# A Griffin-style decoder block on 8 cores: VectorE's convolution work of a block issued in two pieces instead of one

## The chip, the cores and the metric

The kernel runs on the 8 cores of one Trainium2 chip. Each core has its own TensorE (PE), VectorE (DVE), ScalarE (ACT), GpSimd (POOL) and DMA queues; no core talks to another. A core computes one half (1024 tokens) of one of four sequences. The metric is the device time in microseconds of the slowest core.

## The reference, cut to what matters

One layer of a hybrid decoder. What the change touches is the causal depthwise convolution of width 4 over the 3072 channels `xBC`, followed by SiLU. It stands between the input projection and the state-space mixer; the sliding-window attention is computed in the same stretch of the kernel.

```python
u = rmsnorm(h, g_mix[i])
proj = u @ w_in[i]
q, k, v, z, xbc, dt_raw, g_a, g_s = jnp.split(proj, offsets, axis=-1)
...
attn = sliding_window_sink_attention(q, k, v, sinks[i])   # window 128, 16 heads
...
xbc = jax.nn.silu(causal_depthwise_conv(xbc, conv_w[i], conv_b[i]))
xs, bm, cm = jnp.split(xbc, [D_INNER, D_INNER + SSM_GROUPS * D_STATE], axis=-1)
...
y = ssd_chunked(xh, dt, a_neg, bm, cm)
merged = jax.nn.sigmoid(g_a) * out_a + jax.nn.sigmoid(g_s) * out_s
h = h + merged @ w_o[i]
h = h + (jax.nn.silu(f @ w_gate[i]) * (f @ w_up[i])) @ w_down[i]
```

After that come the per-layer embedding and a final norm. None of it is touched.

## The kernel before, in words

Every engine has its own instruction stream, written out by hand. All of them walk through the same list of units, `TICKS`, and what belongs to a unit is issued in the order of that engine's loop body. The first `X0` = 32 units are projections for attention. Then come the convolution blocks: 44 blocks of 128 channels, each of two units `("x", a, b)`, where `a` is the block and `b` = 0 or 1 the half of its 1024 tokens. Units are counted from `X0` here, so block `a` has the units 2a and 2a + 1. The first 20 blocks are of the sequence's other half (they give the incoming state), the last 24 are of this core's own tokens.

For a convolution block the engines do this:

- PE projects 512 tokens per unit (`early_proj`, L609: 16 matmuls).
- ACT copies each half out of PSUM (`evac`, L1088). In the second unit it applies the first of the four taps, with the bias (`first_tap`, L1094), and then the tanh of the block before (`tanh_half`, L1101). SiLU is written as x(1 + tanh x) with halved weights.
- DVE adds the other three taps over all 1024 tokens (`taps`, L1413, three instructions, each waiting for the one before it) and makes the gate product (1 + tanh)·x of the block before (`silu`, L1433). Both stand at the end of the second unit.
- POOL copies the three columns that reach into the next block of tokens (L1824, L1828) and issues the weight loads (L1737). `pre` and `cacc` have `NB` = 3 buffers; `evac` of block n waits for the gate product of block n - 3, and so does POOL's copy.

Between the projections PE has small work, and DVE serves it:

- Attention, 32 groups: scores into a PSUM pair (L698, L702), row maxima on DVE (`maxima`, L1442 to L1444), exponentials on ACT (`exps`, L1110), probabilities turned on PE (L712) three units after the scores and copied by ACT (L1119), times V (L724) five units after, normed on DVE (`normed`, L1456 to L1458), outputs turned (L732). The scores wait for the exponentials of the group before. They stand in units 1, 3, ..., 13, then at 16, 19, 23, ... 49, then in every second unit from 52 to 80.
- The incoming state, 32 steps in units 15 to 22, 23 to 30, 33 to 40 and 43 to 50: PE turns 128 tokens (L681, L682), DVE scales and copies them (L1598, L1600), PE adds them to the state one unit later (L689). The first turn of a group waits for a gate product (`SILU_OF`): that of block 5 in unit 15, block 9 in unit 23, block 14 in unit 33 and block 19 in unit 43.
- The step sizes: in unit 2 a chain of seven small sums on DVE (L1570, L1571), after which ACT takes an exponential (L1215) ahead of `exps`. In units 60, 63, 66 and 69 DVE splits exponents (L1474 to L1481) that PE made (L741).

The turned tokens, turned probabilities, values and turned outputs share two PSUM banks in turn (`paux`, a `Banks` ring): a claim waits until the use two before it has been read. In unit 16 the values' bank is the one from which DVE copies that unit's tokens, and in unit 22 the turned outputs' bank is again that of the unit's own tokens.

In DVE's loop body a unit's work stands in this order: step sizes, exponent split, state copies, `normed`, `maxima`, and last the convolution.

Of the kernel before, what the change touches and what calls it, by code (L numbers as in the profile page):

```python
# [147 lines left out]
def build(NT):  # L148
# [33 lines left out]
    with st:  # L182
# [12 lines left out]
        def C(name, a=None, b=None):  # L195
            o, w = CST[name]
            if a is None:
                return cst[:, o:o + w]
            return cst[:, o + a:o + b]
# [299 lines left out]
        NCB = len(CONVB)  # L499
# [59 lines left out]
        with nc.Block() as block:  # L559
# [781 lines left out]
            def _(e):  # L1341
                step = Count(s_dve)

                def chain(ins):

                    step.up(ins)
                    e.wait_ge(s_dve, step.n)
# [57 lines left out]
                    e.wait_ge(s_paux, paux.filled(rkey))  # L1405
                    e.tensor_tensor(out=r2[:, 0:ncols], in0=paux.bank(rkey)[:, 0:ncols], in1=sinv, op=ALU.mult).then_inc(s_paux_dve, 1)

                def taps(n):
                    blk = CONVB[n][1]
                    s = n % NB  # L1410
                    e.wait_ge(s_tap, n + 1)
                    for j in range(1, 4):
                        ins = e.scalar_tensor_tensor(out=cacc[s], in0=pre[s][:, j:j + TK], scalar=C("convw", blk * 4 + j, blk * 4 + j + 1), in1=cacc[s], op0=ALU.mult, op1=ALU.add)  # L1413
                        if j < 3:
                            chain(ins)
                        else:
                            ins.then_inc(s_conv, 1)

                def silu(n):

                    tag, blk = CONVB[n]
                    if tag == "p":
                        dst = XBX_p[blk // 4 % 2][:, blk % 4, :] if blk < 16 else XBB_p[:, blk % 2, :]
                    else:
                        dst = XBX[:, blk, :] if blk < 16 else XBB[:, blk - 16, :]
                    e.wait_ge(s_th, n + 1)
                    if tag == "p" and blk >= 18:
                        e.wait_ge(s_paux, paux.filled(("s1", (blk - 18) * NT + NT - 1)))
                    elif tag == "p" and 8 <= blk < 16:
                        e.wait_ge(s_paux, paux.filled(("s1", (blk // 4 - 2) * NT + NT - 1)))  # L1430
                    elif tag == "m" and 8 <= blk < 16:
                        e.wait_ge(s_paux, paux.filled(("s1", 4 * NT - 1)))
                    e.scalar_tensor_tensor(out=dst, in0=pre[n % NB][:, 3:3 + TK], scalar=1.0, in1=cacc[n % NB], op0=ALU.add, op1=ALU.mult).then_inc(s_silu, 1)  # L1433
# [109 lines left out]
                for t in range(NTK):  # L1543
                    what, a, b = TICKS[t]
# [44 lines left out]
                    if t in S1_TICK:  # L1589
                        g, c = S1_TICK[t]  # L1590
                        n = g * NT + c
# [15 lines left out]
                    if t in SC_TICK:  # L1607
                        maxima(SC_TICK[t])
                    if what == "x" and b == NG - 1:
                        taps(a)  # L1610
                        if a >= 1:
                            silu(a - 1)
                silu(NCB - 1)
                e.drain().then_inc(s_end["dve"], 1)
                e.wait_ge(s_paux, paux.filled(("at", NT - 1)))
# [112 lines left out]
            def _(e):  # L1728
# [28 lines left out]
                def rope_sum(u, dst):  # L1757
                    r = ROPE[u]
                    _, r1, r2 = scr[r % 2]
                    ncols = dst.shape[1]  # L1760
                    e.wait_ge(s_pacc_dve, pacc.freed(u))
                    e.wait_ge(s_paux_dve, paux.freed(("rot", r)))
                    e.tensor_tensor(out=dst, in0=r1[:, 0:ncols], in1=r2[:, 0:ncols], op=ALU.add).then_inc(s_rope, 1)
# [300 lines left out]
```

## Time and profile before

| | us |
|---|---|
| median of 3 runs | 2356.91 (2355.7 to 2482.35) |
| the profiled execution | 2354.59 |
| its span, slowest core (core 5) | 2353.0 |
| spans of the 8 cores | 2346.0 to 2353.0 |
| PE busy | 2249.0 (96%) |
| DVE busy | 1029.7 (44%) |
| ACT busy | 655.5 (28%) |
| POOL busy | 570.8 (24%) |

The page is of one profiled execution, on its slowest core. Busy time is a share of the whole span; a wait is the idle time in front of an instruction, put down to what released it. The span is the time from the first to the last instruction, so the execution's own time is 1.6 us more. The convolution blocks lie between about 171 and 590 us of the span; behind them come the state-space mixer (its last turned outputs at 786 us), the merge, the feed-forward part and the end.

### The profile page before, as it was taken

How to read it: one execution, taken by the hardware profiler on the slowest of the kernel's cores; microseconds unless marked ns; L12 is line 12 of the kernel's file. 1: busy time of each engine (PE TensorE's matmuls, PEld its weight loads, DVE VectorE, ACT ScalarE, POOL GpSimd, SP SyncE). 2: the span in 40 equal slices, each digit the busy share in tenths (PEclk: the TensorE clock that was granted, in tenths of full speed). 3: DMA queues.
4: the chain of work that ended last, by engine and by line, in shares of the span. 5: the costliest groups of instructions: out<-in, count | busy, mean ns of one | idle time of the engine just before them, and what ended most of it. 6: DMA issues, size and time to landing. Idle time of an engine off the chain costs nothing.

```text
span 2353.0 us, 33972 instructions; the slowest of 8 cores (2346.0 to 2353.0 us)
## 1 busy us (share of the span) xinstructions
PE 2249.0 (96%) x12110; PEld 1067.3 (45%) x12110; DVE 1029.7 (44%) x1558; ACT 655.5 (28%) x1122; POOL 570.8 (24%) x630
## 2 busy tenths in 40 slices
PE   4899899989999999999999999999999999999996
PEld 2454445444455444444444444444444444444442
DVE  4457788788898321111133332322322322324535
ACT  3446555666677301010012000000000000002433
POOL 0130000010686311111133222022021021124665
PEclk8999999999999999999999999999999999999998
DMA  9634242433123444434394273433344333464503
GB/s 247 168 70 69 39 64 47 73 51 58 28 51 60 70 76 79 82 71 80 70 222 85 41 130 72 85 75 73 72 82 80 72 72 75 76 119 72 90 10 134
DMA packets 33939, 193.64 MB, mean 82 GB/s; under 512 B 3696, under 2 KB 5104, under 8 KB 13680
## 3 DMA queue, kind: packets, MB, share of 16 engines
q0 software_dynamic: 23360, 154.94, 37.4%
q1 hardware_dynamic: 10416, 36.54, 4.7%
q8 instruction: 102, 1.67, 0.3%
q14 instruction: 61, 0.50, 0.1%
HBM read 338.00 MB, written 8.39 MB: 147 GB/s over the span
## 4 chain that ended last, share of the span: by engine, by line
PE 86%; DVE 5%; ACT 3%; issue 3%; DMA 1%; POOL 1%; DVEq 0%; SPq 0%; ACTq 0%; POOLq 0%
PE pb L601 52%; PE pb L985 13%; PE pb L609 13%; PE pb L778 2%; DVE arena L1413 1%; ACT arena L1110 1%; DMA arena<-xr 1%; DVE arena L1505 1%; PE pb L646 1%; PE pair L698 1%; DVE arena L1521 1%; PE pb L1008 1%; DVE arena L1433 0%; PE pair L702 0%; PE pb L712 0%
## 5 line engine op out<-in xcount | busy, mean ns | idle before, releaser
L601 PE MATMUL pb<-arena 128*128 128x512 bf16 x5632 | 1224.4, 379 | 3.2 <-DVEq L552 2.2
L601 PEld LDWEIGHTS pb<-arena 128*128 128x128 bf16 x5632 | 551.3, 98 | 670.3 <-issue 8.9
L609 PE MATMUL pb<-arena 128*128 128x512 bf16 (+1 forms) x1760 | 397.8, 381 | 0.0
L985 PE MATMUL pb<-arena 128*128 128x512 bf16 x1408 | 305.0, 379 | 6.7 <-DVE arena L1698 6.7
L1311 ACT ACTIVATE arena<-pb 128x512 f32<-128x512 f32 x88 | 52.3, 597 | 787.6 <-DVE pb L1677 787.6
L609 PEld LDWEIGHTS pb<-arena 128*128 128x128 bf16 x1760 | 167.3, 99 | 193.3 <-issue 14.1
L1660 DVE TENSOR_TENSOR arena<-pb,arena 128x512 f32<-128x512 f32 x224 | 154.7, 690 | 228.5 <-PE pb L985 152.3
L985 PEld LDWEIGHTS pb<-arena 128*128 128x128 bf16 x1408 | 137.4, 98 | 174.6 <-issue 10.1
L1677 DVE TENSOR_TENSOR pb<-pb,arena 128x512 f32<-128x512 f32 x120 | 83.8, 699 | 284.6 <-PE pb L601 270.1
L1413 DVE SCALAR_TENSOR_TENSOR arena<-arena 128x1024 f32<-128x1024 f32 x132 | 172.2, 1304 | 27.6 <-ACT arena L1094 18.1
L1698 DVE TENSOR_TENSOR arena<-pb,arena 128x512 bf16<-128x512 f32 x88 | 60.9, 692 | 244.4 <-PE pb L601 244.4
L1927 POOL TENSOR_TENSOR arena<-arena 128x512 f32<-128x512 f32 x88 | 111.0, 1262 | 231.6 <-ACT arena L1311 231.6
L1910 POOL TENSOR_TENSOR arena<-arena 128x512 f32<-128x512 f32 x88 | 111.4, 1266 | 78.9 <-ACT arena L1286 78.0
L1270 ACT ACTIVATE arena<-pb 128x512 f32<-128x512 f32 x64 | 38.2, 597 | 327.3 <-PE pb L601 327.3
L778 PE MATMUL pb<-arena 128*128 128x512 bf16 x512 | 115.7, 379 | 1.1 <-issue 0.5
L1286 ACT ACTIVATE arena<-arena 128x512 f32<-128x512 f32 x96 | 60.2, 628 | 159.0 <-DVE arena L1660 158.8
L1651 DVE TENSOR_TENSOR arena<-pb,arena 128x512 f32<-128x512 f32 x32 | 22.1, 692 | 179.8 <-PE pb L601 179.8
L1737 POOL DMA_DIRECT2D arena<-w_in x52 | 28.8, 555 | 266.3 <-PE pb L609 121.1
L1088 ACT ACTIVATE arena<-pb 128x512 f32<-128x512 f32 x88 | 52.8, 600 | 138.0 <-PE pb L609 138.0
L1644 DVE TENSOR_TENSOR arena<-pb,arena 128x512 f32<-128x512 f32 x32 | 22.1, 691 | 133.5 <-PE pb L601 133.5
L778 PEld LDWEIGHTS pb<-arena 128*128 128x128 bf16 x512 | 48.3, 98 | 55.3 <-issue 2.2
L1737 POOL DMA_DIRECT2D arena<-w_up x22 | 11.7, 532 | 227.5 <-PE pb L985 119.0
(219 smaller groups left out, 1909.1 us busy)
## 6 DMA issues: line engine op xcount, KB each, us to landing
arena<-w_in POOLq DMA_DIRECT2D x52, 1024.0 KB, 10.0
arena<-w_gate POOLq DMA_DIRECT2D x22, 1024.0 KB, 8.9
arena<-w_up POOLq DMA_DIRECT2D x22, 1024.0 KB, 8.9
arena<-w_down POOLq DMA_DIRECT2D x20, 1024.0 KB, 8.8
arena<-xr SPq DMA_DIRECT2D x8, 1024.0 KB, 18.6
arena<-xpr SPq DMA_DIRECT2D x8, 1024.0 KB, 5.3
arena<-w_ssd_br POOLq DMA_DIRECT2D x8, 1024.0 KB, 9.4
arena<-w_o POOLq DMA_DIRECT2D x8, 1024.0 KB, 12.9
```

The costliest lines, as they stand in the source:

```text
L601: ins = e.matmul(out=bk[:, 0:MW], lhsT=wb[:, k, cb * 128:(cb + 1) * 128], rhs=src[:, k, tg * MW:(tg + 1) * MW], start=(k == 0), stop=(k == ...
L609: ins = e.matmul(out=bk[:, 0:b - a], lhsT=wb[:, k, cb * 128:(cb + 1) * 128], rhs=src[:, k, a:b], start=(k == 0), stop=(k == KC - 1))
L778: ins = e.matmul(out=bk, lhsT=UT[:, k, cs], rhs=w[:, k], start=(k == 0), stop=(k == KC - 1))
L985: ins = e.matmul(out=bk[:, 0:MW], lhsT=wdn[cp][0][:, k, cb * 128:(cb + 1) * 128], rhs=ACTT[:, ring + k, tg * MW:(tg + 1) * MW], start=(k = ...
L1088: e.activation(out=pre[n % NB][:, 3 + tg * MW:3 + (tg + 1) * MW], in_=pacc.bank(key)[:, 0:MW], func=AF.Copy).then_inc(s_pacc_act, 1)
L1286: e.activation(out=sq[i % 2], in_=H[:, m, tg * MW:(tg + 1) * MW], func=AF.Square, scale=D ** -0.5).then_inc(s_hq, 1)
L1413: ins = e.scalar_tensor_tensor(out=cacc[s], in0=pre[s][:, j:j + TK], scalar=C("convw", blk * 4 + j, blk * 4 + j + 1), in1=cacc[s], op0=ALU ...
L1660: e.tensor_tensor(out=hv, in0=acc.bank(key)[:, 0:MW], in1=hv, op=ALU.add).then_inc(s_acc_dve, 1)
L1677: e.tensor_tensor(out=bk, in0=bk, in1=rsH[:, tg, :], op=ALU.mult).then_inc(s_gn, 1)
L1698: e.tensor_tensor(out=ACTT[:, ring + pp * 2 + cb, tg * MW:(tg + 1) * MW], in0=acc.bank(key)[:, 0:MW], in1=sgf[cb][tg], op=ALU.mult).then_i ...
L1910: e.tensor_tensor(out=ssum[:, tg, :], in0=ssum[:, tg, :], in1=sq[i % 2], op=ALU.add).then_inc(s_hs, 1)
L1927: e.tensor_tensor(out=sgf[cb][tg], in0=sgf[cb][tg], in1=rsH[:, tg, :], op=ALU.mult).then_inc(s_sr, 1)
```

## The change

The three taps of DVE are issued in two pieces, and the gate product moves with the second. In unit 2a + 1 (second unit of block a) DVE now issues two taps of block a. In unit 2a + 2, the first of the next block, and behind all else that the unit has on DVE, it issues the third tap of block a and the gate product of block a - 1. After the last unit the third tap of the last block and the last two gate products follow. No instruction is added or removed; PE, ACT, POOL and SP keep their order.

```diff
-                def taps(n):
+                def taps(n, j0, j1):
                     blk = CONVB[n][1]
                     s = n % NB
                     e.wait_ge(s_tap, n + 1)
-                    for j in range(1, 4):
+                    for j in range(j0, j1):
                         ins = e.scalar_tensor_tensor(out=cacc[s], in0=pre[s][:, j:j + TK], scalar=C("convw", blk * 4 + j, blk * 4 + j + 1), in1=cacc[s], op0=ALU.mult, op1=ALU.add)
                         if j < 3:
                             chain(ins)
...
                     if t in SC_TICK:
                         maxima(SC_TICK[t])
                     if what == "x" and b == NG - 1:
-                        taps(a)
+                        taps(a, 1, 3)
+                    if what == "x" and b == 0:
                         if a >= 1:
-                            silu(a - 1)
+                            taps(a - 1, 3, 4)
+                        if a >= 2:
+                            silu(a - 2)
+                taps(NCB - 1, 3, 4)
+                silu(NCB - 2)
                 silu(NCB - 1)
```

On DVE, from block 0's taps in unit 1 to block 1's in unit 3 (L1570, L1571 and L1574 are the step sizes, L1442 to L1444 the maxima), before:

```order
L1413 SCALAR_TENSOR_TENSOR arena<-arena 128x1024 x3
L1570 TENSOR_TENSOR arena<-arena 128x32 x7
L1571 TENSOR_TENSOR arena<-arena 128x256
L1574 TENSOR_TENSOR arena<-arena 128x256
L1442 TENSOR_REDUCE arena<-pair 128x4
L1443 SCALAR_TENSOR_TENSOR arena<-arena 128x4
L1444 TENSOR_TENSOR arena<-arena 128x4
```

and of the change:

```order
L1413 SCALAR_TENSOR_TENSOR arena<-arena 128x1024 x2
L1570 TENSOR_TENSOR arena<-arena 128x32 x7
L1571 TENSOR_TENSOR arena<-arena 128x256
L1413 SCALAR_TENSOR_TENSOR arena<-arena 128x1024
L1574 TENSOR_TENSOR arena<-arena 128x256
L1442 TENSOR_REDUCE arena<-pair 128x4
L1443 SCALAR_TENSOR_TENSOR arena<-arena 128x4
L1444 TENSOR_TENSOR arena<-arena 128x4
```

The third tap has moved behind the sums and ahead of the last step-size product.

On DVE, from block 6's taps in unit 13 to the first state copies of unit 16 (L1456 to L1458 are `normed`, L1598 and L1600 the state copies), before:

```order
L1413 SCALAR_TENSOR_TENSOR arena<-arena 128x1024 x3
L1433 SCALAR_TENSOR_TENSOR arena<-arena 128x1024
L1456 TENSOR_TENSOR arena<-pb,arena 128x4
L1457 RECIPROCAL arena<-arena 128x4
L1458 TENSOR_TENSOR arena<-pb,arena 128x2x2x64
L1598 TENSOR_TENSOR arena<-pb,arena 128x512
L1600 COPY arena<-pb 128x128
L1413 SCALAR_TENSOR_TENSOR arena<-arena 128x1024 x3
L1433 SCALAR_TENSOR_TENSOR arena<-arena 128x1024
L1598 TENSOR_TENSOR arena<-pb,arena 128x512
```

and of the change:

```order
L1413 SCALAR_TENSOR_TENSOR arena<-arena 128x1024 x2
L1456 TENSOR_TENSOR arena<-pb,arena 128x4
L1457 RECIPROCAL arena<-arena 128x4
L1458 TENSOR_TENSOR arena<-pb,arena 128x2x2x64
L1413 SCALAR_TENSOR_TENSOR arena<-arena 128x1024
L1433 SCALAR_TENSOR_TENSOR arena<-arena 128x1024
L1598 TENSOR_TENSOR arena<-pb,arena 128x512
L1600 COPY arena<-pb 128x128
L1413 SCALAR_TENSOR_TENSOR arena<-arena 128x1024 x2
L1598 TENSOR_TENSOR arena<-pb,arena 128x512
```

`normed` of unit 14 now stands ahead of block 6's third tap and block 5's gate product, and the state copies of unit 16 stand directly behind two taps of block 7.

On DVE, from `normed` of unit 21 to the end of unit 23's first state step, with block 10's taps (L1604 keeps the group's state), before:

```order
L1458 TENSOR_TENSOR arena<-pb,arena 128x2x2x64
L1413 SCALAR_TENSOR_TENSOR arena<-arena 128x1024 x3
L1433 SCALAR_TENSOR_TENSOR arena<-arena 128x1024
L1598 TENSOR_TENSOR arena<-pb,arena 128x512
L1600 COPY arena<-pb 128x128
L1598 TENSOR_TENSOR arena<-pb,arena 128x512
L1600 COPY arena<-pb 128x128
L1604 TENSOR_SCALAR arena<-pb,arena 128x512
```

and of the change:

```order
L1458 TENSOR_TENSOR arena<-pb,arena 128x2x2x64
L1413 SCALAR_TENSOR_TENSOR arena<-arena 128x1024 x2
L1598 TENSOR_TENSOR arena<-pb,arena 128x512
L1600 COPY arena<-pb 128x128
L1413 SCALAR_TENSOR_TENSOR arena<-arena 128x1024
L1433 SCALAR_TENSOR_TENSOR arena<-arena 128x1024
L1598 TENSOR_TENSOR arena<-pb,arena 128x512
L1600 COPY arena<-pb 128x128
L1604 TENSOR_SCALAR arena<-pb,arena 128x512
```

The state copies of unit 22 have moved ahead of block 10's third tap and block 9's gate product; those of unit 23 stand behind them as before.

## Rows read from the trace of the kernel before

**Rows 1.** The page, part 1: busy time, share, instructions of each engine.
```profile
PE 2249.0 (96%) x12110; PEld 1067.3 (45%) x12110; DVE 1029.7 (44%) x1558; ACT 655.5 (28%) x1122; POOL 570.8 (24%) x630
```

**Rows 2.** Stretch: us; busy (x) of PE, PEld, DVE, ACT, POOL; PEclk, DMA, GB/s.
```profile
180.00:610.00 430.00, 399.52 (x2653) 196.98 (x2651) 342.17 (x487) 254.61 (x416) 37.90 (x111) 0.98 0.34 57
```

**Rows 3.** Waits of PE, 180 to 610 us: us in total, times, longest.
```profile
PE pair L698 <- ACT arena L1110: 10.2, 10, 3.4
...
PE pb L724 <- DVE arena L1476: 3.8, 2, 1.9
PE pb L732 <- DVE arena L1600: 3.2, 1, 3.2
...
PE pb L724 <- DVE arena L1600: 2.7, 1, 2.7
PE pb L689 <- DVE arena L1600: 1.5, 4, 0.9
PE pb L732 <- DVE arena L1458: 0.6, 1, 0.6
```

**Rows 4.** Timeline, blocks 0 and 1: start, busy us, engine, line, operation [idle].
```profile
179.18 1.23 DVE L1442 TENSOR_REDUCE arena<-pair 128x4 f32<-128x1024 f32 x1 [3.80 <-PE pair L702]
...
180.89 4.06 DVE L1413 SCALAR_TENSOR_TENSOR arena<-arena 128x1024 f32<-128x1024 f32 x3
...
184.87 1.96 DVE L1570 TENSOR_TENSOR arena<-arena 128x32 f32<-128x32 f32 x7
...
189.47 1.01 PE L698 MATMUL pair<-arena 128*128 128x512 bf16 x2 [3.39 <-ACT arena L1110]
...
190.96 4.45 PE L609 MATMUL pb<-arena 128*128 128x512 bf16 x10
```

**Rows 5.** Timeline, unit 14 into unit 15 (blocks 6 and 7).
```profile
241.15 1.22 DVE L1433 SCALAR_TENSOR_TENSOR arena<-arena 128x1024 bf16<-128x1024 f32 x1
...
242.83 0.42 DVE L1458 TENSOR_TENSOR arena<-pb,arena 128x256 bf16<-128x256 f32 x1
...
243.25 0.39 PE L681 MATMUL pb<-arena 128*128 128x128 bf16 x4
```

**Rows 6.** Timeline, block 7's taps and the wait in unit 16.
```profile
245.55 4.06 DVE L1413 SCALAR_TENSOR_TENSOR arena<-arena 128x1024 f32<-128x1024 f32 x3 [0.92 <-ACT arena L1094]
...
250.66 0.68 DVE L1598 TENSOR_TENSOR arena<-pb,arena 128x512 bf16<-128x512 bf16 x1
...
251.62 0.40 PE L724 MATMUL pb<-arena 128*128 128x65 bf16 x8 [2.67 <-DVE arena L1600]
...
251.86 3.62 PE L609 MATMUL pb<-arena 128*128 128x512 bf16 x16
```

**Rows 7.** Timeline, block 10's taps and the wait in unit 22.
```profile
275.56 4.05 DVE L1413 SCALAR_TENSOR_TENSOR arena<-arena 128x1024 f32<-128x1024 f32 x3
...
280.66 0.68 DVE L1598 TENSOR_TENSOR arena<-pb,arena 128x512 bf16<-128x512 bf16 x1
...
281.62 1.01 PE L732 MATMUL pb<-arena 128*128 128x128 bf16 x8 [3.21 <-DVE arena L1600]
...
282.43 6.17 PE L609 MATMUL pb<-arena 128*128 128x512 bf16 x16
```

**Rows 8.** Timeline, units 32 and 33.
```profile
331.69 1.22 DVE L1433 SCALAR_TENSOR_TENSOR arena<-arena 128x1024 bf16<-128x1024 f32 x1
...
333.17 0.38 PE L681 MATMUL pb<-arena 128*128 128x128 bf16 x4 [0.24 <-DVE arena L1433]
```

**Rows 9.** Timeline, unit 60.
```profile
461.12 1.13 PE L741 MATMUL pb<-arena 128*128 128x128 f32 x8 [1.43 <-ACT arena L1119]
...
462.82 0.68 DVE L1474 CAST arena<-pb 128x512 bf16<-128x512 f32 x1
```

**Rows 10.** Timeline, a block of the late stretch with scores in its first unit.
```profile
526.56 0.39 PE L702 MATMUL pair<-arena 64*128 64x256 bf16 x4
...
532.45 1.04 ACT L1101 ACTIVATE arena<-arena 128x1024 f32<-128x1024 f32 x1
```

## The prediction, written before the change was run

> **What bounds the kernel now.** The page first: PE is busy for 2249.0 of 2353.0 us [rows 1], so time can only come out of PE's gaps and out of matmuls at the lower clock. DVE does not bound the whole, and the question is where PE waits for it. The busy time by stretch confines it: the convolution blocks, 180 to 610 us, have PE busy for 399.5 of 430 us at a granted clock of 0.98, and DVE for 342.2, or 80% [rows 2]. Thirty microseconds of gaps are all that a new order of DVE can work on here. The waits say whom PE waits for [rows 3]: the scores for the exponentials 10.2 us in 10 waits, the longest 3.4; claims of a shared bank for DVE's state copies (L1600) 3.2 and 2.7; the state step for the same copies 1.5 in four; the turned outputs for `normed` 0.6; the values for the exponent split 3.8. The timeline then shows what DVE was doing at that moment. In both large bank waits it was in three taps and a gate product, 4.06 + 1.22 us back to back, that stood ahead of a copy PE was waiting for [rows 5 to 7].
>
> **The change, part by part.** No work is added: 44 times, a third tap (4.06 / 3 = 1.35 us, rows 4) and a gate product (1.22 us, rows 5) move behind the next unit's small DVE work. What was behind a run of 5.3 us is now behind 2.7 us, and in exchange the gate product is up to one unit late. No DMA is issued or moved, and SP's queue is not passed. On POOL the copy into the next buffer waits for the gate product of three blocks before, and weight loads are queued behind it; both are needed units later, so I cost this at nothing. If that cover were gone, PE would wait for weights at L609, which it does nowhere in the waits.
>
> 1. *Unit 2.* The sums start at 184.87, as soon as the taps from 180.89 are done; they release the exponential on ACT, then `exps`, then the scores at 189.47, which waited 3.39 us [rows 4]. The sums come 1.35 us earlier and everything behind follows: 1.35. After the 3.39 us the next ten projection matmuls took 4.45 us [rows 4], 0.44 each, the level of 1.2 GHz, where sixteen take 3.62 us, 0.23 each, at 2.4 GHz [rows 6]. Ten at the upper level would be 2.3 us, so 2.1 was lost, and about 0.4 in the scores. The remaining wait is 2.05 us. A wait of 2.67 us was followed by sixteen matmuls in 3.62 us [rows 6]: the clock held. 2.05 is less, so I take the whole 2.5 as won. Bounds 0 and 2.5. Together **3.85**.
>
> 2. *Unit 16.* Two taps from 245.55 end at 248.25; the copies (0.68 at 250.66, with L1600 0.96 in all up to the release at 251.62, rows 6) end at about 249.3. PE was ready at 251.62 - 2.67 = 248.95. The wait shrinks to 0.35: **2.3**.
>
> 3. *Unit 22.* By the order alone, the copies that started at 280.66 start at 275.56 + 2.7 = 278.26, 2.4 us earlier, and the wait of 3.21 becomes 0.8 [rows 7]. But PE arrives earlier by point 2, and DVE, which through unit 16 to 22 has little slack, does not quite follow; carrying both forward with the durations of these rows leaves 1.2 us of wait. I take 2.0; bounds 1.0 and 2.4. The clock fell here too: sixteen matmuls in 6.17 us [rows 7] against 3.62, 2.55 lost. With 1.2 us of wait it should hold. Together **4.55**.
>
> 4. *Small waits.* L689 1.5 us, and 0.6 of the turned outputs for `normed` [rows 3]. Copies and `normed` come 2.6 us earlier relative to the taps. I take **1.8** of 2.1.
>
> 5. *What gets later.* The turn in unit 15 needs block 5's gate product. `normed` now stands ahead of it and takes 243.25 - 242.37 = 0.9 us (the end of L1458, 242.83 + 0.42, less the end of the gate product, 241.15 + 1.22), so it ends at about 243.3 plus the pause for the values, 243.6, and the turn issued at 243.25 waits until 243.8 [rows 5]: **-0.5**. Unit 33 is the same case with less room: there the gate product ended at 332.91 and the turn already waited 0.24 [rows 8]; a `normed` of unit 32 goes in front, +0.95, of which about 0.3 returns since the bank of the next claim is free earlier: **-0.65**. Units 23 and 43 have no `normed` or maxima in the unit before.
>
> 6. *Exponent split in units 60 and 66.* It could start when L741 ends, 461.12 + 1.13 = 462.25, but started at 462.82, behind the gate product [rows 9]. ACT's rows, its next copy and the next scores hang on it: 2 x 0.4 = **0.8**. The other two splits (the 3.8 us of L724 in rows 3) waited for PE and stay.
>
> 7. *The other waits of scores* (10.2 - 3.4 us, rows 3) are ACT's own chain of copy, tap, tanh and exponentials, and stay. The end of the stretch stays: its last taps and both gate products come in the old order.
>
> Sum: 3.85 + 2.3 + 4.55 + 1.8 - 1.15 + 0.8 = 12.15 us. From the profiled execution's 2354.59 that is 2342.4. The undisturbed runs, 2355.7 and the median 2356.91, are 1.1 and 2.3 us above it, so I forecast **2345 us**. All of the gain arises ahead of 610 us and nothing behind it waits for a clock time, so it should reach the end.
>
> One rule speaks against points 1 and 3. Around the waits of units 16 and 22 PE does transposes. The Trainium skill (TensorE: Matmul & The Clock Gate, Part 4: PE-mode transpose) says that matmuls in transpose mode do not count for the clock as other PE work does. By it the gap that counts in unit 22 would be longer than the wait, the clock would fall all the same, and the sum would be 9.6 instead of 12.15. The trace does not bear it out: the 2.67 us wait of unit 16 also followed transposes.
>
> **The rivals.**
>
> *The clock falls anyway* in units 2 and 22, since the remaining waits are not nil. For: both places fell before, and 2.05 us is a gap. Against: unit 16. Gain 12.15 - 2.5 - 2.55 = 7.1: 2350. Chance 0.13.
>
> *The waits only move.* DVE is 80% busy in the stretch, more where state steps and maxima meet. If its load and not its bursts makes PE wait, what is won at one claim is lost at the next, or at the turns of point 5. For: three of the four L689 waits share 1.5 - 0.9 = 0.6 us [rows 3], as where two engines run level. Against: PE has no wait at all for DVE between units 3 and 15, with the same taps and more attention. Gain 0 to 3: 2355. Chance 0.10.
>
> *Slower: the third tap holds up ACT.* In units 52 to 80 scores stand in the first unit, so maxima (180.89 - 179.18 = 1.7 us, rows 4) now go ahead of the third tap; ACT's tanh waits for that tap, and the exponentials, which already delay the next scores, stand behind the tanh. Scores ended at 526.95, so the tap ends at 526.95 + 0.1 + 1.7 + 1.35 = 530.1, and the tanh ran at 532.45 [rows 10]: 2.35 us of room. It decides from the point where the tap comes 2.35 us later than this. One further tap length in each of 15 such blocks would be +20 us, less the 12: 2365. For: it is the only chain in which every block pays. Against: the room. Chance 0.06.
>
> **How the numbers follow.** The forecast's own case, 2340 to 2349, has 0.67; the three rivals 0.13, 0.10 and 0.06; 0.04 for what is not seen here. The lower end adds the unclaimed parts of points 3 to 5 (0.4 + 0.3 + 1.15) and a median that lies as near as 1.1 us to the profile, 2341, and leaves a few for a clock fall that I have not counted: 2337. The upper end takes in the second rival, 2357. Range **2337 to 2357**. A measurement of this kernel can tell about 2% from no change, 47 us; all gaps and clock loss of the stretch together are under 40. So faster by over 2% 0.03, within 2% 0.95, slower 0.02.
>
> **What would show it.** In the profile after: DVE's busy time unchanged at about 1030 us; L732 and L724 waiting for L1600 under 1.5 us together, L689 for L1600 near nil; the longest wait of the scores near 2 us instead of 3.4; sixteen matmuls in 3.6 us behind units 2 and 22; the turns L681 waiting for L1433 about 1.4 us in two waits (0.5, and 0.24 + 0.65); the mixer starting some 12 us earlier. Wrong would be: waits of ACT's L1101 for L1413 in many blocks; scores waiting longer than 0.5 us in each block from unit 52; or a new large wait at a turn with the clock down behind it.

## The result: 10.5 us less, 0.9956 of the time before

| | before | after |
|---|---|---|
| median of 6 runs each, us | 2356.42 (2355.7 to 2482.35) | 2345.9 (2345.0 to 2698.07) |
| ratio, 95% interval | | 0.9956 (0.9945 to 0.9967) |
| profiled execution, us | 2354.59 | 2345.38 |
| spans of the 8 cores, us | 2346.0 to 2353.0 | 2339.1 to 2342.9 |

The forecast was 2345 us in a range of 2337 to 2357, within 2% of the time before. (The high ends of the ranges of runs are executions in which one die ran at a lower clock; the comparisons leave them out.) The total came out close, but it is a sum of terms of which some were too large and some too small, and one loss was not in it at all. The table below shows which.

The page after, part 1 (compare [rows 1]): the busy time of every engine is what it was to within 1%, so what was removed is gaps and matmuls at the lower clock, not work.

```profile
PE 2245.9 (96%) x12110; PEld 1066.7 (46%) x12110; DVE 1028.8 (44%) x1558; ACT 655.5 (28%) x1122; POOL 575.1 (25%) x630
```

The waits of PE after, 180 to 610 us, core 3 (us in total, times, longest; compare [rows 3]):

```profile
PE pair L698 <- ACT arena L1110: 8.2, 10, 2.3
PE pb L724 <- DVE arena L1476: 4.2, 2, 2.3
PE pb L749 <- DVE arena L1523: 4.0, 1, 4.0
PE pb L741 <- ACT arena L1119: 2.9, 2, 1.4
PE pb L681 <- DVE arena L1433: 1.6, 2, 1.2
PE pb L732 <- DVE arena L1600: 1.1, 1, 1.1
```

Against [rows 3]: L724 and L689 no longer wait for the copies of L1600 (2.7 and 1.5 us gone), L732 waits 1.1 instead of 3.2, the scores' longest wait is 2.3 instead of 3.4. In exchange L681 waits for the gate product, 1.6 in two waits, and L724's waits for the exponent split grew from 3.8 to 4.2.

**A ruler for the stage.** The spans of the cores differ by several us outside this stage, so small terms are read inside it. The table gives the time from one block's first tap (ACT's L1094, one for each block) to the next block's, from the timelines of all 8 cores. It is the same on all cores to 0.02 us, save where a clock level is in it; there the smallest and largest stand beside the median. "Best" is the last kernel of the experiments. Steps that are the same everywhere are left out. The two columns before and after, like that of "best", are of one execution each.

| step to block | before | after | best |
|---|---|---|---|
| 1 | 11.77 | 10.71 | 8.63 |
| 2 | 10.02 (9.98 to 11.57) | 10.30 (10.22 to 10.32) | 8.22 |
| 8 | 13.75 (12.06 to 13.75) | 9.87 | 9.87 |
| 10 | 9.46 | 9.21 | 9.21 |
| 11 | 13.94 (13.88 to 15.51) | 10.29 | 9.89 |
| 13, 15, 24, 26 together | 37.69 | 34.77 | 34.80 |
| 17 | 9.88 | 10.39 | 8.99 |
| 30 and 33 together | 23.26 | 22.36 | 22.37 |
| 35 | 12.29 | 13.94 (13.78 to 13.96) | 12.29 |
| all 43 steps | 411.3 (411.1 to 412.6) | 401.1 (400.8 to 401.3) | 393.6 (393.5 to 393.7) |

Of the 10.5 us that the runs show, 10.2 lie here. Behind the stage nothing was won: from the last block's first tap to the end it is 1760.5 us before and 1761.6 after (medians of the cores in the two profiled executions; the cores lie 2.4 us apart). The other kernels below take 1761.6 to 1763.4 there, so some 1 us may be given back behind the stage; no run settles it.

### The profile page after: what moved, and what is told of

Read it like the earlier page. It is cut to its first block, busy times and chain, and to the rows that moved or that the text cites. A ratio compares the mean times of both kernels' runs of the same rounds, so it can differ in the third digit from the quotient of the medians.

```text
span 2342.9 us, 34016 instructions; the slowest of 8 cores (2339.1 to 2342.9 us)
## 1 busy us (share of the span) xinstructions
PE 2245.9 (96%) x12110; PEld 1066.7 (46%) x12110; DVE 1028.8 (44%) x1558; ACT 655.5 (28%) x1122; POOL 575.1 (25%) x630
## 3 DMA queue, kind: packets, MB, share of 16 engines
q8 instruction: 101, 1.65, 0.3%
## 4 chain that ended last, share of the span: by engine, by line
PE 88%; DVE 5%; ACT 3%; issue 2%; DMA 1%; POOL 1%; DVEq 0%; SPq 0%; ACTq 0%; POOLq 0%
PE pb L601 52%; PE pb L609 14%; PE pb L985 13%; PE pb L778 2%; DMA arena<-xr 1%; ACT arena L1110 1%; DVE arena L1413 1%; DVE arena L1505 1%; PE pair L698 1%; PE pb L646 1%; DVE arena L1521 1%; PE pb L1008 1%; PE pair L702 0%; PE pb L712 0%; ACT arena L1101 0%
```

## Where the change won, and where it lost

Timeline of PE after, core 3 (start us, busy us, engine, line, operation, [idle before <- releaser]). First the two places of [rows 6] and [rows 7]:

```profile
248.31 0.41 PE L724 MATMUL pb<-arena 128*128 128x65 bf16 x8
248.55 3.62 PE L609 MATMUL pb<-arena 128*128 128x512 bf16 x16
...
274.04 0.61 PE L712 MATMUL pb<-arena 128*128 128x128 bf16 x8
275.75 0.61 PE L732 MATMUL pb<-arena 128*128 128x128 bf16 x8 [1.10 <-DVE arena L1600]
276.19 3.62 PE L609 MATMUL pb<-arena 128*128 128x512 bf16 x16
```

The wait of unit 16 is gone, that of unit 22 is 1.10, and behind both sixteen matmuls take 3.62 us, 0.23 each, the level of 2.4 GHz. In unit 22 they had taken 6.17 on core 5, and 4.5 to 4.6 on the other seven. Behind the scores of [rows 4], which still wait 2.34 us, the clock did fall once more (16 matmuls in 4.8 to 5.3 us; the first 6 of them, here, in 2.74, or 0.46 each):

```profile
189.55 0.59 PE L698 MATMUL pair<-arena 128*128 128x512 bf16 x2 [2.34 <-ACT arena L1110]
...
190.62 2.74 PE L609 MATMUL pb<-arena 128*128 128x512 bf16 x6
```

The loss that nobody had forecast, unit 69. First the kernel before (timeline of all engines, core 3), then the change (core 3):

```profile
498.79 4.06 DVE L1413 SCALAR_TENSOR_TENSOR arena<-arena 128x1024 f32<-128x1024 f32 x3 [0.87 <-ACT arena L1094]
...
505.50 0.16 DVE L1444 TENSOR_TENSOR arena<-arena 128x4 f32<-128x4 f32 x1
505.54 1.05 PE L741 MATMUL pb<-arena 128*128 128x128 f32 x8
```

```profile
491.57 2.66 DVE L1413 SCALAR_TENSOR_TENSOR arena<-arena 128x1024 f32<-128x1024 f32 x2
494.48 1.23 DVE L1442 TENSOR_REDUCE arena<-pair 128x4 f32<-128x1024 f32 x1 [0.24 <-DVE arena L1413]
...
496.19 1.29 DVE L1413 SCALAR_TENSOR_TENSOR arena<-arena 128x1024 f32<-128x1024 f32 x1
...
496.92 1.05 PE L741 MATMUL pb<-arena 128*128 128x128 f32 x8
...
497.39 1.22 DVE L1433 SCALAR_TENSOR_TENSOR arena<-arena 128x1024 bf16<-128x1024 f32 x1
...
498.52 0.69 DVE L1474 CAST arena<-pb 128x512 bf16<-128x512 f32 x1
...
500.74 0.60 PE L724 MATMUL pb<-arena 128*128 128x65 bf16 x8 [2.31 <-DVE arena L1476]
...
501.15 5.08 PE L609 MATMUL pb<-arena 128*128 128x512 bf16 x16
```

L741 is done at 496.92 + 1.05 = 497.97, and the split (L1474) could start. It starts at 498.52, 0.55 later, behind the third tap and the gate product (where DVE is free, it starts 0.11 after L741's end, see the late blocks below). What stands between the start of block 33's taps and the split is as long as before (6.95 us, against 505.66 - 498.79 = 6.87), but it starts later: before, DVE had been idle for 0.87 us ahead of these taps, which began 7.8 us ahead of L741's end; now they come behind block 32's third tap and a gate product and begin 6.4 us ahead of it. L724 therefore waits 2.31 us instead of 1.89 [rows 3], and with that the clock falls on all 8 cores: 1.65 us for a wait that grew by 0.42.

## The experiments

Each kernel is the changed one with two tables put into it: FIRST(n), how many of block n's three taps stand behind its own second unit, and EARLY(n), whether the gate product of block n-1 stands right behind them there:

```diff
-                        taps(a, 1, 3)
-                    if what == "x" and b == 0:
-                        if a >= 1:
-                            taps(a - 1, 3, 4)
-                        if a >= 2:
-                            silu(a - 2)
+                        if FIRST(a):
+                            taps(a, 1, 1 + FIRST(a))
+                        if EARLY(a) and a >= 1:
+                            silu(a - 1)
+                    if what == "x" and b == 0 and a >= 1:
+                        if FIRST(a - 1) < 3:
+                            taps(a - 1, 1 + FIRST(a - 1), 4)
+                        if not EARLY(a - 1) and a >= 2:
+                            silu(a - 2)
```

The kernel before is FIRST 3, EARLY true for all; the change is 2 and false. The edit of each experiment is given as its two tables. The theory throughout: the gains are local, a wait of PE shrinks by what no longer stands ahead of the instruction that it waits for, and the clock behind it holds if the wait is short. The rivals: waits only move; the clock falls whatever is done; a later tap holds up ACT.

**Only the product moved.**

```diff
+FIRST = lambda n: 3
+EARLY = lambda n: False
```

> All three taps stay in the block's second unit; only the gate product of the block before moves one unit later. Theory 1 (PE waits for small DVE work that stands behind one long run of conv instructions; what counts is the run's length): the run is 4.06 us instead of 5.3 or 2.7, so the wait of the values in unit 16 goes from 2.67 to about 1.4, that of the turned outputs in unit 22 from 3.21 to about 2.0 with the clock up behind it, the four small waits of L689 and the 0.6 of unit 51 go, unit 2 keeps its 3.4 us, unit 69 stays at 1.9, the exponent splits of units 60 and 66 give 0.9, units 15 and 33 cost 0.9. In all 6 to 8 us less than before: about 2349.5. Rival (DVE's load makes PE wait, and waits only move): under 3 us. Rival (only the split of the taps matters): nothing, 2356.

Median 2349.45 us, ratio 0.9966 (0.9944 to 0.9989). The stage is 403.8 us, 7.5 less than before, so of the 10.2 the product alone brings three quarters. Block 0 gains nothing from it (11.77, as before: no gate product stands ahead of unit 2's sums). Steps 13, 15, 24, 26, 30 and 33 are those of the full change to 0.03 us, step 17 loses 0.39, and steps 8 and 11 (medians 10.93 and 12.12) gain 2.8 and 1.8 of their 3.9 and 3.7. In unit 22 the wait is 2.08 us, and behind it the clock held on four cores (step 11 11.3 us) and fell on four (13.0). And step 35 is 12.29: the loss in unit 69 comes with the third tap, not with the product. The total came out as theory 1 had it (2349.5), and both rivals are out: more than 3 us were gained, and the split of the taps is not the only thing that matters.

**Block 33 left whole.**

```diff
+FIRST = lambda n: 3 if n == 33 else 2
+EARLY = lambda n: n == 33
```

> The changed kernel, but block 33 in the old way: its three taps and block 32's product in unit 67. Theory 1: in unit 68 only the maxima remain, the exponent split of unit 69 starts when PE has made its operand, the values wait 1.9 instead of 2.3 us and the clock does not fall, so the step from block 34's to block 35's first tap goes from 13.9 back to 12.3 us and nothing else changes: 1.6 us less than the changed kernel, about 2344.3. Rival (the 1.6 us are POOL's or the DMA's, or a shift of all later blocks): the step stays at 13.9 or the loss turns up in another block.

A miss. Median 2345.2 us, ratio 0.9957 (0.9942 to 0.9972), and step 35 is still 13.8 on seven cores and 12.59 on one, where the clock held after the same wait. That the step stays was the sign of the rival (POOL, the DMA or a shift of later blocks), but it is not the rival's cause. The timeline of DVE and PE on core 7 shows why:

```profile
488.29 1.28 DVE L1415 SCALAR_TENSOR_TENSOR arena<-arena 128x1024 f32<-128x1024 f32 x1
...
489.49 1.31 DVE L1435 SCALAR_TENSOR_TENSOR arena<-arena 128x1024 bf16<-128x1024 f32 x1
...
491.60 4.05 DVE L1415 SCALAR_TENSOR_TENSOR arena<-arena 128x1024 f32<-128x1024 f32 x3
...
496.97 1.05 PE L741 MATMUL pb<-arena 128*128 128x128 f32 x8
...
498.41 0.69 DVE L1476 CAST arena<-pb 128x512 bf16<-128x512 f32 x1
...
500.64 0.57 PE L724 MATMUL pb<-arena 128*128 128x65 bf16 x8 [2.17 <-DVE arena L1478]
```

Block 33 has its three taps together again, but the third tap and a gate product from the blocks ahead still come at 488.29, in the unit before, and push the taps of block 33 to 491.60. The split is late again, by 498.41 - 498.02 = 0.39 us, and the wait is 2.17. The theory named the wrong block: with block 33 whole, it is block 32's late third tap, 1.2 us, that is longer than the room of some 0.9 us. A run further down tries blocks 32 and 33 together.

**The change in block 0 alone.**

```diff
+FIRST = lambda n: 2 if n == 0 else 3
+EARLY = lambda n: n != 0
```

> Only block 0's third tap is moved behind unit 2's sums; all other blocks in the old way. Theory 1: the scores' wait in unit 3 is 2.3 instead of 3.4 us, first tap of block 1 1.1 us earlier, and by how much the clock recovers another 0 to 1.2; everything behind it as before: 1 to 2.3 us less than before, about 2355. If gains of one place are lost at the next (waits only move), the waits of units 16 and 22 grow and the gain is gone by block 11.

Median 2355.24 us, ratio 1.0006 (0.9995 to 1.0017): nothing won, a miss. What had been named as the sign of waits that only move, a gain gone by block 11, nearly came (0.1 to 0.5 us of it were left there on seven cores): step 1 gained its 1.05 us, and step 8 lost 0.35 us on the five cores whose clock had already fallen in unit 16, and 2.04 on the three where it had held (these had gained 2.3 in steps 1 and 2). The rest went in steps 2, 11 and 33. In unit 16 the timelines of the two kernels say how. DVE, then PE, in the experiment (core 1):

```profile
245.75 1.28 DVE L1415 SCALAR_TENSOR_TENSOR arena<-arena 128x1024 f32<-128x1024 f32 x1 [0.92 <-ACT arena L1094]
247.49 2.67 DVE L1415 SCALAR_TENSOR_TENSOR arena<-arena 128x1024 f32<-128x1024 f32 x2 [0.46 <-DVE arena L1415]
```

```profile
252.17 0.40 PE L724 MATMUL pb<-arena 128*128 128x65 bf16 x8 [3.02 <-DVE arena L1602]
252.41 5.30 PE L609 MATMUL pb<-arena 128*128 128x512 bf16 x16
```

In the kernel before the three taps run without a gap [rows 6]. Here DVE stands still for 0.46 us between the first and the second, though the work is the same and in the same order, and PE waits 3.02 us instead of 2.67. The clock then falls on all 8 cores, where before it had fallen on five and held on three. A second such shift makes step 33 12.02 instead of 11.66. So it is not DVE's load that takes the gain back, but this pause, and the clock behind it. Where such a pause stands follows from the position in DVE's instruction stream (see the end).

**The change in blocks 7 and 10 alone.**

```diff
+FIRST = lambda n: 2 if n in (7, 10) else 3
+EARLY = lambda n: n not in (7, 10)
```

> Only blocks 7 and 10 are split (third tap and the preceding product one unit later), all other blocks in the old way. Theory 1 (gains are local and add): block 7 to 8 takes 9.5 instead of 12.1 to 13.8 us, block 10 to 11 10.3 to 10.6 instead of 14 to 15.5, the rest as before: 6.5 to 8 us less than before, about 2349. Rival (load): less than half of that, with longer waits at L689 or L681 in units 17 to 24.

Two executions, 2348.62 and 2350.08 us, are too few for a ratio. The stage is 404.1 us on the median core, 7.2 less than before. Step 8 is 9.87, as with the full change, step 11 is 10.48. Two blocks of 44 carry seven tenths of the gain, and of longer waits in units 17 to 24 there is one of L689, 0.3 us (step 10 is 0.2 longer). Local gains, not a smoother load: the rival by which waits only move is out for these two blocks. Small gains did move, as block 0 alone showed.

**Late blocks: the product alone; the others as in the change.**

```diff
+FIRST = lambda n: 3 if n >= 32 else 2
+EARLY = lambda n: False
```

> The change, except that blocks 32 and 33 take all three taps behind their own second unit and move only the product. Question: why the split in unit 69 cost 1.6 us in the change and still did with block 33 whole. Theory 1: the third tap of block 32, issued one unit later, stands ahead of block 33's taps on VectorE and pushes them, the maxima and the split behind them; without it the split waits for TensorE's L741 again, the wait ahead of L724 in unit 69 is 1.9 us instead of 2.3, the clock holds, and the step from block 34 to 35 is 12.3 us instead of 13.9, the other steps as in the change: stage some 1.6 us shorter than the change's (399.5). Theory 2: the product that is moved into the next unit is what pushes the split: the step stays at 13.8 to 14.

The edit keeps the taps together in all blocks from 32 on, not in 32 and 33 alone; the later ones come behind unit 69, and every other step is the change's to 0.05 us. One execution, 2342.9 us. Step 35 is 12.29 on all 8 cores, the stage 399.4 (399.3 to 399.5), 1.7 less than the change. In the timeline (core 0) the split waits for L741 again and not for DVE's own queue, L724 waits 1.89, and the clock holds:

```profile
498.23 0.69 DVE L1476 CAST arena<-pb 128x512 bf16<-128x512 f32 x1 [0.89 <-PE pb L741]
...
500.46 0.40 PE L724 MATMUL pb<-arena 128*128 128x65 bf16 x8 [1.89 <-DVE arena L1478]
...
500.70 3.62 PE L609 MATMUL pb<-arena 128*128 128x512 bf16 x16
```

So the late third taps of blocks 32 and 33 are the cause of the loss in unit 69, and block 32's alone is enough for most of it (block 33 left whole, above); theory 2, the product, is out.

**Block 0: one tap ahead of the sums, and none.**

```diff
+FIRST = lambda n: 1 if n == 0 else 2
+EARLY = lambda n: False
```

> The change, except that only one tap of block 0 stands ahead of the sums in unit 2, and two taps and the product come a unit later. Theory 1 (the scores of unit 2 wait for VectorE's taps ahead of the sums, by 1.33 us for each tap): the wait ahead of L698 falls from 2.3 to 1.0 us, and the 16 matmuls behind it take 3.6 instead of 5.0 to 5.3 us because the clock does not fall: 2.3 to 3.0 us less than the change in the steps to blocks 1 and 2. Theory 2 (the clock falls here whatever the wait, since TensorE comes out of a stretch at the low level): the wait falls by 1.33, the 16 matmuls keep 5 us or more, and the gain is 1.3 us.

```diff
+FIRST = lambda n: 0 if n == 0 else 2
+EARLY = lambda n: False
```

> The change, except that no tap of block 0 stands ahead of the sums in unit 2: all three and the product come a unit later. Theory 1: the scores' wait of unit 2 is gone (under 0.3 us) and the 16 matmuls behind it take 3.6 us: 3.3 to 4.2 us less than the change in the steps to blocks 1 and 2. Theory 2 (the wait has a second cause behind the taps, such as ScalarE's exponentials of the unit): a wait of 1 us or so stays, and the gain is that of one tap alone, 2.3 to 3.0 us.

Each of the two kernels has one execution, 2341.44 and 2339.71 us. One tap (timeline of PE, core 7):

```profile
188.32 0.59 PE L698 MATMUL pair<-arena 128*128 128x512 bf16 x2 [0.95 <-ACT arena L1110]
...
189.17 3.63 PE L609 MATMUL pb<-arena 128*128 128x512 bf16 x16
```

With one tap the wait is 0.95 and the clock holds; steps 1 and 2 take 17.95 us against 21.01 of the change, 3.06 less. With none there is no wait, sixteen matmuls take 3.63, and the steps take 16.85, 4.16 less. In both, theory 1. Together with the two kernels above that is a row of four: three, two, one and no tap ahead of the sums give a wait of 3.39, 2.34, 0.95 and none. Between two taps and one it falls by 1.39, a tap with the pause behind it; from three to two only by 1.05. The timelines of DVE show the difference: before, the sums start 3.98 us after the taps (180.89 to 184.87, [rows 4]), in the change 2.92 (182.02 to 184.94, core 3), 1.06 less, and 0.24 of these 2.92 are a pause behind the second tap.

**All three taps late: the slower rival where its condition is met.**

```diff
+FIRST = lambda n: 0
+EARLY = lambda n: False
```

> All three taps and the product of every block come one unit after the block's own second unit, nothing stays there. It tries the slower rival of the prediction (the taps come so late that ScalarE's tanh waits for them, and the exponentials and TensorE behind it) where its condition is met: the change left 2.35 us between the third tap and the tanh of a late block, and two more taps (2.7 us) are put ahead of it. Theory 1 (the rival's mechanism is real but needs more than 2.35 us): the tanh waits for taps in most late blocks, some 0.4 us or more each, and over the stage the gains ahead of unit 23 stay (units 2, 16, 22) while from block 30 on some 3 to 8 us are lost against the change: stage sum 396 to 405, 2341 to 2352 in all. Theory 2 (the tanh has more room than that, since the taps start right behind the unit's maxima): no tanh waits, stage sum 393 to 397, 2338 to 2341, with the loss of unit 33 (L681 waiting for the product) 1.2 us or more.

Median 2373.12 us, ratio 1.0078 (1.0060 to 1.0096): slower than the kernel before, with a stage of 428.7 us (426.7 to 430.6). The mechanism of theory 1 is seen, but it is not the whole, and the size was missed by a factor of three to nine (27.6 us more than the change, 3 to 8 were expected). The waits of ACT and then of PE in this kernel, 180 to 640 us, core 4, and one such place in its timeline:

```profile
ACT arena L1101 <- DVE arena L1415: 16.4, 17, 4.1
```

```profile
PE pair L698 <- ACT arena L1110: 14.6, 9, 3.2
PE pb L681 <- DVE arena L1435: 8.7, 4, 3.1
PE pb L724 <- DVE arena L1478: 6.6, 2, 3.5
```

```profile
465.97 1.22 DVE L1444 TENSOR_REDUCE arena<-pair 128x4 f32<-128x1024 f32 x1
...
467.67 4.06 DVE L1415 SCALAR_TENSOR_TENSOR arena<-arena 128x1024 f32<-128x1024 f32 x3
...
471.83 1.06 ACT L1101 ACTIVATE arena<-arena 128x1024 f32<-128x1024 f32 x1 [2.35 <-DVE arena L1415]
472.79 1.55 ACT L1110 ACTIVATE arena<-pair,arena 128x256 bf16<-128x256 f32 x4
...
474.49 1.01 PE L698 MATMUL pair<-arena 128*128 128x512 bf16 x2 [3.01 <-ACT arena L1110]
...
476.80 4.04 PE L609 MATMUL pb<-arena 128*128 128x512 bf16 x16
```

The maxima stand ahead of the taps, the tanh waits 2.35 us for them, the exponentials stand behind the tanh, and the scores wait 3.01. PE's two score matmuls then take 1.01 us together where they take 0.59 at the upper level. The expectation had priced the tanh's waits alone, at 0.4 us each. It left out the exponent splits (L724: 6.6 us in two waits), the turns (L681: 8.7 us in four), and the lower clock behind a long wait: step 35 took 13.0 to 17.0 us here. Nor did the gains ahead of unit 23 all stay. Units 2 and 22 kept theirs, but in unit 15 the turn waits 3.14 us for its gate product, and step 8 takes 14.2 us, more than before the change. Steps 3 to 27, ahead of the late blocks, cost 13.8 us against the change, and steps 28 to 43 18.2. How much of the 18.2 is the tanh's chain was not tried by itself.

**Each block as its place wants it.**

```diff
+FIRST = lambda n: 0 if n == 0 else 1 if n == 10 else 2 if n < 17 else 3
+EARLY = lambda n: n in (6, 15)
```

> Each block takes the division that its place wants: block 0 no tap ahead of unit 2's sums; block 10 one tap in its own unit; blocks 6 and 15 two taps with the preceding block's product right behind them, since L681 of units 15 and 33 waits for that product; blocks 17 to 33 all three taps and only the product a unit later; the others as in the change. Theory 1 (gains are local and add up): against the change 3.3 to 4.2 in unit 2, 1.1 in unit 22 (its wait of 1.1 gone), 0.3 and 1.2 in units 15 and 33, 1.6 in unit 69: 7 to 8 us less than the change, 2338 us, 0.992 of the kernel before; stage sum 393 to 394. Theory 2 (what is taken away in one place comes back at the next wait): under 4 us less than the change, 2342 or more.

The edit keeps all three taps together from block 17 to the last, not only to block 33.

Median 2338.78 us, ratio 0.9922 (0.9906 to 0.9938), and a stage of 393.6 us, 7.5 less than the change: theory 1, the gains add. Block 0 gave 4.16, unit 69 1.65, step 17 1.40, and step 11 0.40 where 1.1 was expected: in unit 22 the wait went from 1.10 to 0.70 only (timeline, core 5).

```profile
269.67 0.22 PE L682 MATMUL pb<-arena 128*128 128x128 bf16 x1
...
270.06 0.69 DVE L1600 TENSOR_TENSOR arena<-pb,arena 128x512 bf16<-128x512 bf16 x1 [1.30 <-PE pb L682]
...
271.03 0.61 PE L732 MATMUL pb<-arena 128*128 128x128 bf16 x8 [0.70 <-DVE arena L1602]
```

DVE is not late here: it has been idle for 1.30 us when PE's turn (L682) is done, copies at once, and L732 follows. The 0.70 is the length of PE's own chain of turn, copy and release of the bank, and no order of DVE's taps takes it away. In unit 15 the wait of L681 is gone, but step 8 stays at 9.87: L724 of unit 16 now waits 0.5 us for the copies in its place, the one spot of this kernel where a wait only moved. This kernel beats the kernel before and the change and is the version to keep; it is some 18 us below the kernel before and some 7 below the change.

## Why the forecast was right in its sum and wrong in steps

The profile behind the forecast was that of core 5, so its terms are held against core 5 before and after.

| step | forecast | measured, core 5 | other cores |
|---|---|---|---|
| 1, unit 2 | 3.85 | 2.2 | 0.7 to 2.4 |
| 2 and the loss in unit 15 | 1.8 | 2.2 | 2.2 to 3.9 |
| 3, unit 22 | 4.55 | 5.2 | 3.6 |
| 4, small waits | 1.8 | 3.2 | 3.2 |
| 5, loss in unit 33 | -0.65 | -0.51 | -0.51 |
| 6, splits of units 60 and 66 | 0.8 | 0.9 | 0.9 |
| the other splits, unit 69 | 0 | -1.67 | -1.5 to -1.7 |
| sum | 12.15 | 11.3 | 10.0 to 10.5 |

(Terms from the steps of the table: 1 is steps 1 and 2, 2 is step 8, 3 is step 11, 4 is steps 10, 13, 15, 24 and 26; they add up to the measured sum within 0.3 us.)

That 2345 lies within 1 us of the 2345.9 measured is in part luck. The sum was 0.8 us too large on core 5 and about 2 on the others, because errors of up to 1.7 us in single terms cancelled. And 2345 stands 2.6 us above what the sum itself gives, 2342.4, by the step from the profiled execution to the other runs.

*Step 1 was over by 1.6.* Two things failed. The wait shrank by 1.05 instead of 1.35, and about 1.1 of the 2.5 us of clock came back. That a wait of 2.05 us is shorter than one of 2.67, behind which the clock had held, was taken as enough; after 2.34 us it fell on all 8 cores. The 2.67 us of unit 16 was no safe comparison, as the other cores of the same execution show: there the same wait was followed by sixteen matmuls in 5.30 us on cores 0, 6 and 7 and in 3.62 on 1, 3 and 5 (2 and 4 were slow too). The forecast read one core, on which it had held. The mechanism itself (unit 2's sums behind the taps) is shown by the row of four. Here the first rival was right, though it priced the whole 2.5 us for this unit.

*Steps 2 and 3 were right in mechanism.* Unit 16's wait went entirely, forecast 0.35; unit 22's is 1.10, forecast 1.2; L681 in unit 15 waits 0.35, forecast 0.5. The clock behind unit 22 held. That the turned outputs themselves ran 0.4 us faster (1.01 to 0.61) was left out of the sum. The rule that was weighed there (the Trainium skill, TensorE: Matmul & The Clock Gate, Part 4: PE-mode transpose) would have had it fall; with 1.10 us of wait between two groups of transposes the trace shows 3.62 us for the sixteen matmuls, against it. On the median core steps 2 and 3 exchange sizes with the forecast, since which of units 16 and 22 had lost how much to the clock before differs from core to core.

*Step 4 was under by 1.4*, four fifths of its size: steps 13 (1.03) and 26 (1.16) gained most. The waits of L689 and of the turned outputs that it had summed, 2.1 us, are indeed gone from the list of waits. Most of the rest is in how a wait is read. In step 26 L689 starts at 414.08 and L732 at 415.07 before, 0.99 us apart with a listed wait of 0.61; after, they start at 402.74 and 402.95, 0.21 apart with none. The gain is 0.78, since without a wait the next group starts 0.17 us ahead of the listed end of the one before (402.74 + 0.38 = 403.12). Five such waits, and one of L689 of 0.09 (at 263.71) that the list is too coarse to show, hide about 1.0 us; 2.1 + 0.1 + 1.0 is the 3.2 measured.

*Steps 5 and 6 were right in place and nearly in size.* L681 in unit 33 waits 1.24 in the trace, 1.00 more than before where 0.95 was forecast; the wait of 0.33 of L712 is gone, the 0.3 that was to return; and the step lost 0.51.

*"The other two splits (the 3.8 us of L724 in rows 3) waited for PE and stay" is the step that failed outright.* In unit 63 it held (1.89 before, 1.88 after). In unit 69 the split did wait for PE before, with DVE free by then, but the room was 0.9 us (505.66 to the end of L741 at 506.59), and block 32's third tap, moved ahead of block 33's taps, is 1.2 us on top of what stood there. With all three of them in place and the product alone late DVE is idle for 0.89 us at L741. What stands ahead now, and how long it is, was asked for units 60 and 66 and not for 69. With the clock it cost 1.67.

*The rivals.* Waits that only move: out for the bulk of the gain, by blocks 7 and 10 alone, though block 0's gain by itself was lost again. The slower one: not seen in the change (the tanh waits for a tap once in the stage, at its end, as the row of ACT's waits after shows; before, it was 4.1 us, also once), but real, by all taps late. *Step 7:* the scores' waits behind the first went from 6.8 to 5.9 us, and the 0.9 are the two splits of step 6; the rest held.

```profile
ACT arena L1101 <- DVE arena L1413: 4.2, 1, 4.2
```

## What to carry to other kernels

Ahead of an instruction that another engine waits for, count the bursts, block by block: two blocks of 44 carried seven tenths of this gain, and one rule for all blocks lost 1.7 us in the one place where the cover was thin. Before taking "this wait costs nothing behind it" from one core's trace, look at the same place on all cores. A move that is right for each place by its own (none, one, two or three taps) brought another 7 us over one that is the same everywhere.

## What the runs showed of the chip

- The same wait in the same execution, 2.67 us in unit 16, left TensorE at the upper clock level on cores 1, 3 and 5 and at the lower on 0, 6 and 7 (3.62 against 5.30 us for sixteen matmuls). These three are the cores on which the sixteen matmuls behind unit 2's wait had taken 5.8 to 5.9 us instead of 4.3 to 4.4. After 1.89 us in unit 69 the clock held on all cores of every kernel that had this wait there. After 2.08 in unit 22 (only the product moved) it held on four cores and fell on four; after 2.17 in unit 69 (block 33 whole) it held on one and fell on seven; after 2.31 there it fell on all 8 in the change, and with one tap of block 0 ahead it held on four (step 35 12.7 us) and fell on four (13.9). The length of the wait alone does not say which it will be.
- DVE stood still for 0.46 us between two taps of the same block in the kernel with block 0 alone changed, and not in the kernel before; the same pause stands in the changed kernel ahead of L1443 in unit 3. No semaphore of another engine ends it. Its place is a matter of counting. Number DVE's instructions in the trace, its waits included, from 0: in the changed kernel the pauses stand at 315 and 827, with block 0 alone changed at 315, 443, 2235, 2363 and 2491, with blocks 7 and 10 alone at 699, 955, 1211 and 3387, on every core. All of these are 59 more than a multiple of 128; at the other such numbers a wait or running work can hide a pause. In the kernel before, number 443 is the wait behind block 7's second tap, which that tap hides; splitting block 0's taps adds one wait to DVE's stream, so that number 443 is the second tap itself, and the pause shows. What DVE does there (fetching instructions would fit) no run here tests.
- A piece of two taps is followed by a pause of 0.24 to 0.31 us where DVE goes on at once with something else (494.48, above), and of 0.17 ahead of another tap; three taps are followed by none [rows 4]. In the code every tap but the third is followed by a wait for its own end (`chain`). Of the 0.3 us missing in unit 2's wait this is 0.24.
